# A hybrid decoder step on one core: the order of the first loads, and where the norm weights are transposed

### What does this kernel compute?

```python
def rms_norm(x, g):
    x32 = x.astype(jnp.float32)
    y = x32 * lax.rsqrt(jnp.mean(x32 * x32, axis=-1, keepdims=True) + EPS)
    return (y * g.astype(jnp.float32)).astype(x.dtype)

h = rms_norm(x, norm1_g[l]) @ w_in[l]      # then split, heads, attention, ...
```

### Which lines change?

SyncE issues x tiles 0 to 3, then the three loads of gains, then x tile 4, then panel 0 and the rest as before. (The change is described as "all five tiles of x first"; the code puts the gains ahead of tile 4, as the condition `t == 3` stands behind the load of tile 3.) TensorE transposes tiles 0 to 4 without a break; then it waits until tile 3 has been copied out of banks 2 and 3 and transposes the gains. VectorE copies them after the ten halves of x. Nothing is computed otherwise or elsewhere.

```diff
             for t in range(NTILE):
                 src = ...
                 e.dma_start(x_rows[0:tile_rows(t), t, :], src).then_inc(x_loaded[t], 16)
-                if t == 0:
+                if t == 3:
                     load_gains(0)
-                if t == 3:
-                    load_panel(0)
-            for p in range(1, RAW_RING):
+            for p in range(RAW_RING):
                 load_panel(p)
@@ TensorE
-                if t == 3:
-                    turn_gains(0)
-                    e.wait_ge(free(("gains",)), emptied(("gains",)))
                 e.wait_ge(x_loaded[t], 16)
...
+            e.wait_ge(x_filled, 2 * (NTILE - 1))
+            turn_gains(0)
             e.wait_ge(x_filled, 2 * NTILE)
@@ VectorE
-                if t == 3:
-                    take_gains(0)
...
+
+            take_gains(0)
```

### Where does the old version spend its time?

How to read it: one execution, slowest core, us unless ns; L and a number is a source line. 1 busy time by engine, 2 the same in 40 slices (tenths; PEclk the granted TensorE clock), 3 DMA queues, 4 the chain that set the end, 5 groups by cost and what they waited for, 6 DMA issues and landing times.

```text
span 1857.1 us, 34677 instructions
## 1 busy us (share of the span) xinstructions
PE 1777.3 (96%) x13454; PEld 1702.2 (92%) x13454; DVE 1059.7 (57%) x2042; ACT 794.5 (43%) x1515; POOL 786.9 (42%) x508
## 2 busy tenths in 40 slices
PE   7998999999999999999999999999999999999998
PEld 6997888899989999999999878878899899999998
DVE  4655786235588627627536658642356874475463
ACT  4443214565456426426433422146544563363352
POOL 2322442432346547536333333425233574474452
PEclk8999999999999999999999999999999999999999
DMA  5232225214313413413132222241143233233122
GB/s 152 69 86 58 56 69 142 68 35 114 86 52 93 124 58 91 124 54 86 49 80 69 71 72 70 71 134 49 29 132 91 65 95 103 63 103 108 49 63 77
DMA packets 285709, 151.52 MB, mean 82 GB/s; under 512 B 17830, under 2 KB 284138, under 8 KB 285546
## 3 DMA queue, kind: packets, MB, share of 16 engines
q1 hardware_dynamic: 285546, 149.30, 29.4%
HBM read 141.89 MB, written 7.37 MB: 80 GB/s over the span
## 4 chain that ended last, share of the span: by engine, by line
PE 73%; DVE 15%; issue 3%; ACT 3%; SPq 3%; DMA 1%; POOL 1%; DVEq 0%; ACTq 0%; POOLq 0%
PE prod L1355 39%; PE prod L1409 8%; PE prod L1411 8%; PE prod L1410 8%; PE aux L1767 2%; DVE scores L2708 2%; DVE top L2706 1%; PE aux L1468 1%; PE aux L1757 1%; SPq L1181 1%; DVE in_lo L2255 1%; SPq L1187 1%; PE aux L1529 1%; PE aux L1731 1%; DVE t_lo L2435 1%
## 5 line engine op out<-in xcount | busy, mean ns | idle before, releaser
L1799 POOL TENSOR_TENSOR w_lo<-w_raw,w_hi 128x1024 fp32r<-128x1024 f32 (+1 forms) x158 | 370.8, 2347 | 771.6 <-ACT w_hi L1898 764.1
L1355 PE MATMUL prod<-in_hi,w_hi 128*128 128x288 f32 x1504 | 346.0, 312 | 7.3 <-DVE in_lo L2495 5.0
L1355 PE MATMUL prod<-in_lo,w_hi 128*128 128x288 f32 x1504 | 323.8, 297 | 0.0
L1355 PE MATMUL prod<-in_hi,w_lo 128*128 128x288 f32 x1504 | 323.6, 297 | 0.0
L1898 ACT ACTIVATE w_hi<-w_raw 128x1024 fp32r<-128x1024 f32 (+1 forms) x158 | 163.1, 1032 | 251.4 <-PE prod L1355 251.3
L1355 PEld LDWEIGHTS prod<-in_hi,w_hi 128*128 128x128 f32 x1504 | 240.9, 191 | 24.0 <-issue 18.6
L1355 PEld LDWEIGHTS prod<-in_lo,w_hi 128*128 128x128 f32 x1504 | 244.5, 191 | 0.0
L1355 PEld LDWEIGHTS prod<-in_hi,w_lo 128*128 128x128 f32 x1504 | 243.9, 190 | 0.0
L1409 PE MATMUL prod<-t_hi,ff_hi 128*128 128x288 f32 x704 | 209.5, 298 | 1.4 <-DVE ff_lo L2378 1.1
L1355 PE MATMUL prod<-mid_hi,w_hi 128*128 128x288 f32 x960 | 207.6, 298 | 2.0 <-DVE mid_lo L2255 2.0
L1410 PE MATMUL prod<-t_lo,ff_hi 128*128 128x288 f32 x704 | 208.1, 296 | 0.0
(11 more groups left out here) (318 smaller groups left out, 3235.9 us busy)
## 6 DMA issues: line engine op xcount, KB each, us to landing
w_raw<-in_w_in SPq DMA_DIRECT2D x76, 512.0 KB, 3.8
ff_gate<-in_w_ffn_gu SPq DMA_DIRECT2D x44, 512.0 KB, 5.2
ff_up<-in_w_ffn_gu SPq DMA_DIRECT2D x44, 512.0 KB, 4.0
w_raw<-in_w_ffn_down SPq DMA_DIRECT2D x32, 512.0 KB, 4.1
w_raw<-in_w_o SPq DMA_DIRECT2D x16, 512.0 KB, 4.0
w_raw<-in_w_ffn_down SPq DMA_DIRECT2D x16, 384.0 KB, 3.4
k_pages<-in_cache_k SPq DMA_DIRECT2D x32, 128.0 KB, 2.0
v_pages<-in_cache_v SPq DMA_DIRECT2D x32, 128.0 KB, 2.0
```

The source lines that it names most:

```text
L1355: ins = e.matmul(slot(g)[:, h, :], w[:, slot_w, i * P:(i + 1) * P], a[:, i, h * HALF:(h + 1) * HALF], start=first, stop=last)
L1799: e.tensor_tensor(w_lo[:, p % 2, 0:n], w_raw[:, p % RAW_RING, 0:n], w_hi[:, p % 2, 0:n].bitcast(F32), ALU.subtract).then_inc(w_lo_done, 1)
```

### How long did it take before?

| | before |
|---|---|
| median of 3 executions | 1863.31 us (1859.59 to 1866.23) |
| the profiled execution, its own time | 1858.9 us |
| its span, first to last instruction | 1857.1 us |
| PE / PEld busy | 96% / 92% |
| DVE, ACT, POOL busy | 57%, 43%, 42% |
| mean granted TensorE clock | 0.989 of full |

### Did it help?

About level: a run takes 0.24% less time than it did.

| | before | after |
|---|---|---|
| median (17 executions each, taken side by side) | 1862.4 us | 1857.57 us |
| lowest to highest | 1859.59 to 1867.7 | 1855.91 to 1864.3 |
| ratio, 95% interval | | 0.9976 (0.9968 to 0.9984) |
| profiled execution, own time | 1858.9 us | 1856.87 us |
| its span | 1857.1 us | 1855.1 us |

The change makes the kernel 0.24% faster: 4.8 us between the medians, 4.5 by the ratio (interval 3.0 to 6.0). That is inside the 0.3% bound, and 1.2 us under the forecast of 1858.8.

What follows compares the result with a forecast made beforehand. TensorE, 96% busy, was taken to bound the kernel, so only its start could move: `w_hi` from 17.02 to 12.5, products 4.5 us sooner. From the median 1863.3 this gave 1858.8, range 1854.8 to 1863.5.

Steps and rivals of the forecast that it cites:

- the sum: Whole kernel: first product 4.5 us sooner, at 16.7 instead of 21.25, with the shift staying to the end.
- the spacing of 1.4: Load queue: tiles 1 to 3 land 1.4 us apart at the full rate, tile 3 at 9.0 instead of 10.6.
- the price of the gains' place: SyncE's queue: gains behind tile 3 let tiles 1 to 3 be issued 1.04 us sooner, the length of the gains' issue.
- Needs panel 0: 12.5: ScalarE: `w_hi` of panel 0 waits for panel 0's landing and begins at 12.5, bounds 12.3 to 13.2, instead of 17.02.
- The gains' transposition: End of x's transposes: gains ready between 13.0 and 13.7; in the slow case the first `in_hi` is 0.3 late, but hidden.
- From `w_hi` to the first product: Start of panel 0: the first product follows `w_hi` by 4.23 us, as the first `in_lo` is held up by GpSimd's `w_lo`.
- The clock: TensorE, panel 0: products again start at half clock for 3.9 us, costing 2.0; a high clock would gain only 0.3.
- Panel 0 late (A): Rival, loads: panel 0 again takes 9.3 us and lands at 13.9; gain 3.1, time 1860.2; chance 0.18.
- The change without effect (B): Rival, loads: tile 4's lateness is its own load's, landing at 14.6; gain 0.4, time 1862.9; chance 0.07.
- Slower by the clock (C): Rival, TensorE: half clock lasts longer; gain gone at 9 us longer, 1868.9 at 20 us longer; chance 0.05.
- The larger gain (D): Rival, start: panel 0 lands early and the clock stays high; gain 5.0, time 1858.3; chance 0.10.
- 1854.4: Profiled execution: its own time of 1858.9 us before, less the gain of 4.5.

Runs made afterwards that it cites:

- tile4_last: The changed kernel with x tile 4 loaded last, behind panels 0 to 2; 1865.28 us against 1861.98 before, one execution.
- only_gains_moved: The change without panel 0's move: gains loaded behind tile 3 and transposed at the end, panel 0 still ahead of tile 4; 1859.87 us, ratio 0.9987 to before.
- squares_after: The changed kernel with ScalarE's square of tile 4, Ln and Exp moved behind the eight `in_hi`; 1858.53 us, ratio 0.9979 to before.
- gains_transposed_early: The change's loads, but gains transposed and copied ahead of tile 3 as in the kernel before; 1858.64 us, ratio 0.9983 to before.
- only_transpose_late: The kernel before, loads unchanged, with only the gains' transposition and copy moved to the end of x's transposes; 1862.28 us against 1862.96.
- gains_late: The changed kernel with the three gains' loads behind panel 2 instead of ahead of tile 4; 1861.76 us against 1861.98 before, one execution.
- clock_kept: The changed kernel with 26 extra, unneeded identity transposes on TensorE behind the gains' transposition; 1857.01 us against 1861.45 before, ratio 0.9974.
- halves_clock: The kernel of halves with 20 extra identity transposes on TensorE between the gains' transposes and the first product; 1855.76 us against 1862.96 before, ratio 0.9955.
- halves: The kernel of squares_after with panel 0's `w_hi` and `w_lo` each made in two halves; 1856.66 us against 1861.98 before, ratio 0.9969.

### Why was the prediction right, and where it was not?

**The time.** 1858.8 was forecast and 1857.57 measured; a gain of 4.5 beside 4.5 by the ratio. That the two agree so closely is luck, as the interval reaches from 3.0 to 6.0. The traces' own measure, which leaves out the scatter of the rest of the run, is 4.17 at the first product and 4.06 at the mark: the sum was 0.3 to 0.4 too high.

**Loads.** Tile 1 was due at 6.2 and landed at 6.4, tile 2 at 7.6 and 7.7. Two of the steps failed. Tile 3 was due at 9.0 by the spacing of 1.4 and came at 9.7; tile 4 was bounded by 9.7 to 10.4 and came at 10.8. The term that was mis-sized is the spacing: tile 4's packets enter the queue before tile 3 is through and take the rate to 189 GB/s for both, so it is 2.0 behind tile 2. tile4_last, without tile 4 there, gives 1.5. The spacing of 1.1 between tiles 3 and 4 lies in its bounds of 0.7 to 1.4. Panel 0, due at 12.5, came at 12.4, and that is luck too: tile 3 was 0.7 late, and panel 0 followed it by 12.41 - 9.68 = 2.7, where the sum had 3.5 and bounds of 2.8 to 4.2. Two misses cancelled.

**Whose move brings it.** The working took the gains' 1.04 us of issue at their own length, and on its terms 2.7 was expected of panel 0's move alone and 1.6 of the gains'. The runs show the reverse, 1.1 and 2.35. The step that failed is the price of the gains' place. Beside only_gains_moved, the kernel before has tiles 1 to 3 later by 1.3 to 1.4 us, panel 0 by 1.9 and tile 4 by 2.35: more than the 1.04 of issue from the first tile on, and growing through the low stretch, which is 1.5 to 2 us longer when the gains stand behind tile 0. The forecast of the whole was spared by that, as both moves are made together: 4.17 at the first product beside 4.5.

**ScalarE.** "Needs panel 0: 12.5" named the wrong limit. Tile 3 landed at 9.68, its square began at 9.76, tile 4's at 10.94, and `w_hi` came 1.9 behind that, at 12.84, 0.4 after panel 0. The 1.9 was right (and again here); its start was 0.4 to 0.6 late. Tile 3's square was over at 10.92, and tile 4, landed at 10.82, would have let it begin hardly sooner. squares_after shows panel 0 as the limit only with that work moved away.

**The gains' transposition.** The gains were due between 13.0 and 13.7 and were there at 13.20 + 0.17 = 13.37. ScalarE was ready for them only at 13.79, so nothing was late and nothing had to be hidden. gains_transposed_early (4.24 from `w_hi` to product, early) and only_transpose_late (the first product where tile 4's landing puts it) agree that its place is free for the first product.

**From `w_hi` to the first product.** 4.23 was taken from before; 17.08 - 12.84 = 4.24. gains_late shows why: 1.86 from `in_hi` to product with no `w_lo` beside it.

**The clock.** Half clock for 4.1 us of products, 8.48 for the 48, where 3.9 and 8.37 were expected. That the stretch came out so near to 3.9 is luck: in the other kernels it was 3.5 to 5.8 us, which by the working's own 0.5 us a microsecond is up to 0.9 us of time. That keeping the clock would give 0.3 was borne out by clock_kept, 0.22. The cover that was named, `in_lo` behind panel 1's `w_lo`, is the right one: in halves_clock, with it gone, the clock is worth 1.83.

**Rivals.** Panel 0 late (A): no, 12.4 and not 13.9. The change without effect (B): no, though tile 4's own load does slow its neighbours, which was the grain of truth in it. Slower by the clock (C): no, it rose near 21.2. The larger gain (D): no, as the clock fell.

**The profiled execution.** 1854.4 was forecast for it and 1856.87 came. The working took one execution's own time as a base to subtract from; that base was 1.75 us quicker from 1364 to 1499 than the execution after, as the leads of 3.75 and 2.0 show. With the 0.4 by which the sum was too high and the 0.3 lost between the mark and 1364, that makes the 2.5. Medians of 17 do not hang on one such execution.

### What carries over to other kernels?

Where all of a first stage waits for a handful of loads, issue the large ones back to back, and put small loads behind them: here three tiny ones after the first tile cost 2.35 us where their issue takes 1.04. Then count what the engine behind the loads still has to do, as it may be the limit before any load is. Price a sooner start only where it has settled, a panel or two later: work that starts at half clock, or meets an instruction that blocks it, gives part of the gain back (in halves 1.8 us became 1.1 at half clock).

### What was not expected of the hardware?

- The stretch at 189 to 210 GB/s lasts 3 to 4 us when the gains' loads are issued between tile 0 and tile 1, and about 1.5 when they stand behind tile 3, behind panel 2 or ahead of all. Tile 4 is in flight in each case. How a gap in the issue, 5 us earlier, lengthens it was not found.
- Panels run at 289 or 290 GB/s by themselves (290 from 10.5 to 12 in the change), prompt tiles at 395.
- In the change the granted clock fell to half in the gap between the gains' transpose (12.68) and the first product (17.08). It did not fall in clock_kept, where extra transposes fill that gap up to 15.7. It did fall in halves, in a gap of 2.5 us. Once products run it rises again after 3.5 to 5.8 us, differently from kernel to kernel.
- The same 289 or 290 matmuls back to back took 37.4 us in one execution and 38.4 in another (292 and 296 ns for one of the products), with the granted clock at 1.00 in both. The quick one was seen in one of fourteen profiled executions. What decides it stays open.
